# A two-layer hybrid decoder step on one core: earlier releases, a split input load, a moved list swap and reordered rounds

### Which function is being tuned?

```python
def _trunk(x, pos, mem_k, mem_v, past, W):
    for l in range(DEPTH):                       # DEPTH = 2
        h = _rms(x, W['norm_mix'][l])
        if l % 2 == 0:                           # differential attention beside a gated recurrence
            y, k_rows, v_rows, s_new = _ab_mixer(h, pos, l, j, W, past_kv, s0)
        else:                                    # sparse attention over the keys that an indexer picks
            y, k_rows, v_rows, ik_rows = _c_mixer(h, pos, j, W, past_c)
        x = x + y
        x = x + _cross_attn(_rms(x, W['norm_x'][l]), mem_k[l], mem_v[l], W['w_xq'][l], W['w_xo'][l])
        f, conv_state = _conv_ffn(_rms(x, W['norm_ffn'][l]), l, W, ...)
        x = x + f
    return _rms(x, W['norm_final']), stacked

def _ab_mixer(...):
    qa, ka, va, qb, fb, ib, gb = _split(h @ W['w_in_ab'][j], AB_SPLITS)
    o_a = _rms(_diff_attention(...), W['diff_subln'][j]) * (1.0 - lam_init)
    o_b, s_new = _hgrn2(...)                     # s_new is an output too
    o_b = _rms(o_b, W['hgrn_onorm'][j]) * jax.nn.silu(hd(gb))
    y = jnp.concatenate([o_a, o_b], axis=-1) @ W['w_out_ab'][j]

def _dsa_attend(q, iq, iw, q_pos, ik_all, fetch, topk):
    isc = jax.nn.relu(jnp.einsum('bthd,bsd->bths', iqb, ik_all))
    isc = jnp.einsum('bths,bth->bts', isc, iwb)
    top, sel = lax.top_k(isc, topk)              # 128 of the prompt's keys, 256 of a sample's 1032
    ksel, vsel = fetch(sel)
    s = jnp.einsum('btkgd,btjkd->btkgj', qg, ksel) * scale
    p = jax.nn.softmax(jnp.where(jnp.isfinite(top), s, -jnp.inf), axis=-1)
    return jnp.einsum('btkgj,btjkd->btkgd', p, vsel)
```

### What was edited?

The input x is loaded in two passes, the first 512 columns of all rows and then the others, and the transposes wait for their pass. The swap of the two lists goes from GpSimd's queue to SyncE's, ahead of the first c_out weights. The four banks for the recurrence's states are opened one by one. The barrier of all engines before c_out is replaced by waits for what is read. VectorE subtracts the high part of the differential output before the first level's result and not after the fourth, drains for the sample states' store after the second state update and not after ab_diff, and in ab_out makes low parts after the block's residual add. In the sparse layer the rotation of the keys comes after 18 rounds and not 22, and some key copies and weight splits change places.

```diff
@@ -379,7 +379,7 @@
 
 
         first_in = sem("first_in")
-        x_in = [sem(f"x_in{i}") for i in range(NTILE)]
+        x_in = [[sem(f"x_in{e}_{i}") for i in range(NTILE)] for e in range(2)]
         ident_in = sem("ident_in")
         mix_in, gains_in = sem("mix_in"), sem("gains_in")
         pages_in = sem("pages_in")
@@ -621,10 +621,17 @@
             for r in (8, 9):
                 sp.dma_start(L["grow"][r:r + 1, :], A["norm_final"].unsqueeze(0)).then_inc(gains_in, 16)
             sp.dma_start(pt[0:1, :], A["page_table"].rearrange("b n -> (b n)").unsqueeze(0)).then_inc(pages_in, 16)
+            def swap_lists():
+                sp.wait_ge(handoff["lists"], 1)
+                for e in range(2):
+                    sp.dma_start(L["tops_other"][64 * e:64 * e + 64], L["tops"][64 - 64 * e:128 - 64 * e]).then_inc(swapped, 16)
+
             for kind, n in LOADS:
                 if kind == "w":
+                    if n == first_slot["c_out"]:
+                        swap_lists()
                     if n == 1:
-                        sp.wait_ge(x_in[3], 16)
+                        sp.wait_ge(x_in[0][4], 16)
                     load_weights(n)
                     if n == NW - 1:
                         small_operands()
@@ -657,11 +664,6 @@
                     pool.wait_ge(hi_done, n + 1)
                     nc.gpsimd.tensor_tensor(slot_view(WL, NW, n), slot_view(W, NW, n), plain(slot_view(WH, NV, n)),
                                             ALU.subtract).then_inc(lo_pool, 1)
-
-            def swap_lists():
-                pool.wait_ge(handoff["lists"], 1)
-                for e in range(2):
-                    pool.dma_start(L["tops_other"][64 * e:64 * e + 64], L["tops"][64 - 64 * e:128 - 64 * e]).then_inc(swapped, 16)
 
             def sample_states():
 
@@ -723,9 +725,7 @@
                         add_squares(name)
                 if n == first_kc + NC_:
                     a, z = POOL_RUNS[1]
-                    rests(a, z - 3)
-                    swap_lists()
-                    rests(z - 3, z)
+                    rests(a, z)
                 if kind[0] != "m":
                     load_cache(pool, n, 1)
             add_squares("c_out")
@@ -899,7 +899,7 @@
 
             def turn_inputs(e):
                 for i, (c0, rows) in enumerate(COLS):
-                    pe.wait_ge(x_in[i], 16)
+                    pe.wait_ge(x_in[e][i], 16)
                     tr_unit("A", [(c * 128, L["x_tok"][0:rows, i, (4 * e + c) * 128:(4 * e + c + 1) * 128]) for c in range(4)])
 
             turn_inputs(0)
@@ -1160,8 +1160,9 @@
             pe.wait_ge(handoff["diff_lo"], 1)
             diff_block(0)
             wait_tr()
-            held = [open_bank("D") for _ in range(4)]
+            held = []
             for i in range(4):
+                held.append(open_bank("D"))
                 for e in range(H):
                     ins = mm(bank(held[i])[:, e * 128:e * 128 + 128], KD[:, i, e, :], ib[:, i, e * 128:e * 128 + 128],
                              start=True, stop=True)
@@ -1695,9 +1696,15 @@
                 cs_turn(p)
             pe.wait_ge(handoff["p_copied"], DP + 4 * (NB // 2) - 1)
             cp_values(4 * (NB // 2) - 1, last)
-            barrier()
+            wait_tr()
             tj.use(6, 7)
-            project_features("c_out", oX_c, "D")
+            pj.align(NBANK, 3)
+
+            def pair_ready(k):
+                if k == 6:
+                    pe.wait_ge(handoff["p_copied"], DP + 4 * (NB // 2))
+
+            project_features("c_out", oX_c, "D", pair_ready)
             cross_and_ffn(1, "c_out")
             turn_back(1)
             mean_by_token("down11")
@@ -1852,9 +1859,11 @@
                     if after:
                         after(b)
 
-            for i in range(4):
-                act.dma_start(L["x_tok"][:, i, :], A["x_prompt"][0, i * 128:i * 128 + 128, :]).then_inc(x_in[i], 16)
-            act.dma_start(L["x_tok"][0:64, 4, :], A["x_sample"].rearrange("b t d -> (b t) d")).then_inc(x_in[4], 16)
+            for e in range(2):
+                half = slice(512 * e, 512 * e + 512)
+                for i in range(4):
+                    act.dma_start(L["x_tok"][:, i, half], A["x_prompt"][0, i * 128:i * 128 + 128, half]).then_inc(x_in[e][i], 16)
+                act.dma_start(L["x_tok"][0:64, 4, half], A["x_sample"].rearrange("b t d -> (b t) d")[:, half]).then_inc(x_in[e][4], 16)
             tj.use(5, 6, 7)
             tr("D")
 
@@ -2027,12 +2036,11 @@
             act.wait_ge(handoff["decay_d"], len(LEVELS))
             fn(L["QK2"], L["QK2"], ACT.Exp).then_inc(handoff["decay_e"], 1)
             fn(L["B"], L["B"], ACT.Exp).then_inc(handoff["decay_e"], 1)
+            S["slot"] += 16
+            ahead(S["slot"] + 1)
             keys_and_values(3)
-            S["slot"] += 16
             for i in range(4):
                 tr_copy("A", L["KD"][:, i, :, :], view=lambda t: t.rearrange("p (h k) -> p h k", h=H))
-                if i == 1:
-                    ahead(S["slot"] + 1)
             tr_copy("A", L["KDs"], view=lambda t: t[:, 0:256].rearrange("p (e k) -> p e k", e=2))
             ahead(S["slot"] + 3)
 
@@ -2358,8 +2366,8 @@
                 cp_turned(a)
                 if more:
                     cs_keys(1, range(1), "DA")
+                cp_turned(a + 1)
                 cp_exp(a + 2)
-                cp_turned(a + 1)
                 if more:
                     cs_keys(1, range(1, 2), "DA")
                 cp_exp(a + 3)
@@ -2369,8 +2377,10 @@
                 if more:
                     cs_exp(p + 1)
                 tr("D")
-            barrier()
             tj.use(6, 7)
+            pj.align(NBANK, 3)
+            act.wait_ge(stores, 16 * S["stores"])
+            act.wait_ge(handoff["p_out"], DP + 4 * (NB // 2))
             fetch_memory(1)
             residual("c_out")
             cross_and_ffn(1)
@@ -2414,6 +2424,13 @@
                     yield b
                 ahead(min(S["slot"] + 3, end))
 
+            def blocks_late(name):
+
+                for b in ORDER[name]:
+                    yield b
+                    S["slot"] += len(b)
+                    ahead(S["slot"] + 2)
+
             def pass_by(name, units, between=None, end=len(stream)):
 
                 for b, _ in enumerate(blocks(name, end)):
@@ -2494,10 +2511,10 @@
                 dve.wait_ge(handoff["mem_root"], l + 1)
                 v_.reciprocal(mem_rs, mem_sd).then_inc(handoff["mem_rstd"], 1)
 
-            def residual(name, after=None):
+            def residual(name, after=None, late=False):
 
                 pj.align(3)
-                for b, _ in enumerate(blocks(name)):
+                for b, _ in enumerate((blocks_late if late else blocks)(name)):
                     both = xT[:, 2 * b:2 * b + 2, :]
                     v_.tensor_tensor(both, both, pair(), ALU.add).then_inc(proj_dve, 3)
                     if name in NORMS:
@@ -2812,15 +2829,14 @@
             pass_by("b_values", 5)
             dve.wait_ge(proj_done, pj.uses(len(pj.who)))
             decays(2)
+            dve.wait_ge(handoff["diff_hi"], 1)
+            v_.tensor_tensor(oL_ab[0], oT[:, 0:4, :], plain(xL[:, 4:8, :]), ALU.subtract).then_inc(handoff["diff_lo"], 1)
             attend_level(0, LEVELS[0])
             for n in range(2, len(LEVELS)):
                 if n + 1 < len(LEVELS):
                     decays(n + 1)
                 product(n)
                 attend_level(n - 1, LEVELS[n - 1])
-                if n == 4:
-                    dve.wait_ge(handoff["diff_hi"], 1)
-                    v_.tensor_tensor(oL_ab[0], oT[:, 0:4, :], plain(xL[:, 4:8, :]), ALU.subtract).then_inc(handoff["diff_lo"], 1)
 
             dve.wait_ge(handoff["qk_used"], len(LEVELS) - 1)
             KS = L["QK2"]
@@ -2917,6 +2933,7 @@
             rooted(1)
             ruled(0)
             new_states(1)
+            dve.drain().then_inc(handoff["states"], 1)
             gated(3)
             rooted(2)
             o_rest(0)
@@ -2935,8 +2952,7 @@
             o_rest(4)
             diff_block(3)
             S["slot"] += 4
-            dve.drain().then_inc(handoff["states"], 1)
-            residual("ab_out")
+            residual("ab_out", late=True)
 
             def cross_and_ffn(l):
                 pj.align(3)
@@ -3257,13 +3273,13 @@
                 if n:
                     dve.wait_ge(handoff["cq_rot"], n)
                 rotate_tiles("c_tm", (i0, i1), rows, 0, 8, 128, rope16, 16, "cq_rot")
-            largest(6, 22)
+            largest(6, 18)
             dve.wait_ge(proj_act, pj.count("A", units[2][-1] + 1))
             dve.wait_ge(handoff["cq_rot"], 3)
             rotate_tiles("c_tm", (0, 4), 128, 1024, 2, 128, rope16, 16, "ck_rot")
             dve.wait_ge(handoff["ck_rot"], 1)
             rotate_tiles("c_tm", (4, 5), 64, 1024, 2, 128, rope16, 16, "ck_rot")
-            largest(22, 32).then_inc(handoff["lists"], 1)
```

(15 more changed lines are left out.)

### What did one profiled run look like?

How to read it: one execution, slowest core, us unless ns; L and a number is a source line. 1 busy time by engine, 2 the same in 40 slices (tenths; PEclk the granted TensorE clock), 3 DMA queues, 4 the chain that set the end, 5 groups by cost and what they waited for, 6 DMA issues and landing times.

```text
span 2254.0 us, 37291 instructions
## 1 busy us (share of the span) xinstructions
PE 2109.1 (94%) x15230; PEld 1890.5 (84%) x15230; DVE 1233.9 (55%) x2035; ACT 708.7 (31%) x1085; POOL 270.5 (12%) x243
## 2 busy tenths in 40 slices
PE   8988899899989999999998998888998999999997
PEld 6756698788968999999996576668986999999996
DVE  4456466855443566436644799663533466625652
ACT  5244434322231322212234325342322322212222
POOL 0022003430000100000003235320100100000001
PEclk9999999989999999999999999998999999999998
DMA  5377324323353222222224124642343222222221
GB/s 188 115 236 254 123 75 125 110 71 122 131 178 110 82 78 83 85 81 79 80 77 126 49 79 168 198 132 75 128 156 133 75 76 84 85 83 77 85 72 59
DMA packets 220860, 249.26 MB, mean 111 GB/s; under 512 B 18498, under 2 KB 175436, under 8 KB 220486
## 3 DMA queue, kind: packets, MB, share of 16 engines
q1 hardware_dynamic: 199162, 196.22, 27.4%
q0 software_dynamic: 9936, 28.78, 4.0%
q10 hardware_dynamic: 11592, 21.88, 2.8%
HBM read 233.63 MB, written 13.00 MB: 109 GB/s over the span
## 4 chain that ended last, share of the span: by engine, by line
PE 76%; DVE 13%; issue 3%; ACT 3%; DMA 2%; SPq 1%; POOL 0%; PEld 0%; PEldq 0%; DVEq 0%; POOLq 0%; ACTq 0%
PE PS L832 52%; PE PS L810 5%; PE PS L892 5%; PE PS L1264 1%; PE PS L1279 1%; DVE arena L3218 1%; DVE arena L3216 1%; DVE arena L3251 1%; DVE arena L3248 1%; DVE stat L2543 1%; PE PS L1113 1%; DMA C<-in_cache_diff_k 1%; PE PS L1586 1%; DVE arena L2450 1%; PE PS L1143 1%
## 5 line engine op out<-in xcount | busy, mean ns | idle before, releaser
L832 PE MATMUL PS<-xr_r,WH 128*128 128x288 f32 (+2 forms) x1920 | 570.7, 297 | 1.6 <-POOL W_r L658 1.6
L832 PE MATMUL PS<-hT_r,WH 128*128 128x288 f32 (+2 forms) x1856 | 551.1, 297 | 4.9 <-issue 2.2
L832 PE MATMUL PS<-hT_r,W_r 128*128 128x288 f32 (+2 forms) x1856 | 550.2, 296 | 0.0
L2407 DVE TENSOR_TENSOR W_r<-W,WH 128x1024 fp32r<-128x1024 f32 (+1 forms) x219 | 283.8, 1317 | 363.7 <-ACT WH L1722 362.8
L832 PE MATMUL PS<-arena_r,WH 128*128 128x224 f32 (+2 forms) x1920 | 439.9, 298 | 1.5 <-issue 1.5
L1722 ACT ACTIVATE WH<-W 128x1024 fp32r<-128x1024 f32 (+1 forms) x262 | 266.3, 1034 | 492.2 <-PE PS L832 312.1
L832 PEld LDWEIGHTS PS<-xr_r,WH 128*128 128x128 f32 x1920 | 363.4, 189 | 2.3 <-issue 2.3
L832 PEld LDWEIGHTS PS<-hT_r,WH 128*128 128x128 f32 x1856 | 350.3, 189 | 7.6 <-issue 6.4
L832 PEld LDWEIGHTS PS<-hT_r,W_r 128*128 128x128 f32 x1856 | 350.2, 189 | 0.0
L832 PEld LDWEIGHTS PS<-arena_r,WH 128*128 128x128 f32 x1920 | 326.8, 190 | 2.6 <-issue 2.6
L832 PE MATMUL PS<-arena_r,W_r 128*128 128x288 f32 (+2 forms) x704 | 208.7, 296 | 0.0
(11 more groups left out here) (439 smaller groups left out, 3075.6 us busy)
## 6 DMA issues: line engine op xcount, KB each, us to landing
W<-in_w_ffn_in SPq DMA_DIRECT2D x176, 256.0 KB, 3.3
W<-in_w_ffn_out SPq DMA_DIRECT2D x40, 512.0 KB, 3.4
W<-in_w_in_ab SPq DMA_DIRECT2D x28, 512.0 KB, 3.7
C<-in_cache_mem_k SPq DMA_DIRECT2D x10, 1024.0 KB, 8.2
C<-in_cache_diff_k POOLq DMA_DIRECT2D x32, 256.0 KB, 4.1
C<-in_cache_diff_k SPq DMA_DIRECT2D x32, 256.0 KB, 3.7
C<-in_cache_diff_v POOLq DMA_DIRECT2D x32, 256.0 KB, 4.9
C<-in_cache_diff_v SPq DMA_DIRECT2D x32, 256.0 KB, 4.6
```

The source lines that it names most:

```text
L832: ins = mm(o, w[:, k, c * 128:c * 128 + 128], v(k0 + k)[:, t0:t1], start=opens and first and k == 0 and e == 0, stop=last and k == nk - 1 ...
L2407: v_.tensor_tensor(slot_view(WL, NW, n), slot_view(W, NW, n), plain(slot_view(WH, NV, n)), ALU.subtract).then_inc(lo_done, 1)
```

### How long did it take before?

| what | value |
|---|---|
| median of 3 runs | 2245.79 us |
| the profiled execution | 2255.73 us, span 2254.0 us |
| TensorE matmul | 2109.1 us busy (94%), 15230 instructions |
| VectorE, ScalarE, GpSimd | 1233.9 us (55%), 708.7 us (31%), 270.5 us (12%) |
| mean granted TensorE clock | 0.971 of full speed |
| TensorE before the first recurrence product (L1166) | waits 1.6 us for VectorE's residual add (L2850) |
| TensorE before the first block of ab_diff (L832) | waits 1.6 us for GpSimd's split (L658) |
| VectorE before L2797 at 397.7 and 407.6 us | idle 2.37 and 2.13 us |
| list swap of the sparse layer | issued by GpSimd at 1407.2 us; VectorE goes on at 1410.6 us and ends the selection at 1423.1 us |

### What did the forecast say?

TensorE, busy 94% of the span, was taken to bound the kernel. Terms of 3 + 5 + 3 + 2 + 2.5 + 4 + 2 gave 21.5 us, taken as 18 for new waits: 2228 us, range 2218 to 2239.

### Faster or slower?

Run time went down by 1.3%.

The changed kernel takes 2215.18 us (median of 4 runs, 2212.36 to 2221.73) beside 2245.13 us before, 30 us less; the ratio is 0.9872, 95% interval 0.9847 to 0.9896. The forecast was 2228 us with a range from 2218. Timed again later in a second series, the two kernels stood at 2221.08 and 2249.0 us, 28 us apart, a ratio of 0.9881 (0.9856 to 0.9905); this second median lies inside the range.

The account below looks back on a forecast made before the run.

Parts of the forecast that it names:

- new waits at the next engine: Whole kernel: some of the summed 21.5 us would be lost to such waits, so 18 us were taken.
- 1.5 us behind one gap: ab_out projection: about 1.5 us of slow clock behind the 3.4 us wait, counted within that term's 5 us.
- a fraction behind another: Key transposes: the 2.7 us wait ends together with its clock, counted as 3 us.
- The differential split in the recurrence levels: Recurrence levels: VectorE's 4.25 us split moved forward ends TensorE's 5.8 us wait, part reappearing earlier; 3 us.
- The state store: ab_out projection: store starts some 20 us sooner, so TensorE's 3.4 us wait goes, with slow clock behind it; 5 us.
- Key rotation and list swap: Sparse stage: earlier rotation ends the 2.7 us wait, 3 us; swap ends a 3.5 us wait but delays selection, 2 us.
- The reordered rounds: Reordered rounds: 2 us gained, given as an estimate.
- The barrier ahead of c_out: Start of c_out: removing the barrier gains 2 us.
- The input in two passes: Input load: the halved input gains 2 us, given as an estimate.
- Lazy banks and the first ab_diff slot: Lazy bank opening and earlier split of the first ab_diff slot: two waits of 1.6 us, 2.5 us together.

Follow-up runs that it names:

- the second trace: The changed kernel itself, nothing altered, run and profiled again on the chip of the other runs; 2221.08 us, ratio 0.9881, profiled span 2212.7 us.

### Why was the forecast too small?

The forecast was faster by 18 us, 2228 us in a range from 2218 to 2239; 2215.2 us were measured. The direction held. The step that failed is the last one, from the single gains to the time. The gains came to 21.5 us, and 3.5 were taken off for "new waits at the next engine". TensorE's clock stood in the sum only as 1.5 us behind one gap and a fraction behind another. The runs show 22.4 us at equal clock (time multiplied by the mean granted clock of each run, 2189.1 to 2166.7), with nothing to take off, and another 7 us from the mean granted clock, 0.9739 before over 16 runs and 0.9768 after over 8. So of the 11.4 us between the 18 forecast and the 29.4 between the plain means, 7 are the clock, 3.5 the deduction and 0.9 the gains themselves. That the gains came so near is partly luck: one was put far too low and others too high, as below.

The main cause of the measured 30 us: TensorE bounds the kernel, and its waits fell from 144.9 to 125.0 us, by the earlier state store, the reordered sparse stage and the moved split above all; and it ran more of its matmuls at 2.4 GHz. That the removed waits raised the clock is likely but not shown for each. With the state store late again TensorE idled 134.7 us and the mean clock fell to 0.9747; with the c_out barrier back it was 128.8 us and 0.9768; but with the old sparse stage it was 133.1 us, and the clock stayed at 0.9768.

The terms, each against the price at equal clock of putting it back (the standard errors are 0.9 to 2.5 us, so only the store's and the sparse stage's are well clear of nothing, and the waits in the traces say more than the small prices):

- **The differential split in the recurrence levels, 3 us forecast.** With the split back where it was the kernel took 3.4 us more (standard error 2.2), and its trace 8.1 us more in the levels. The size is open between the 3.4 and the 5.8 us of the wait; the mechanism was wrong. The forecast let part of the 5.8 us wait reappear since the split would meet too little idle time of VectorE. The 5.8 us went whole, because the split had cost more than its own 4.3 us: it pushed the two products behind it onto GpSimd's weight splits, where they took 3.40 and 3.36 us, and they take 1.22 each now. The 2.2 us wait that appeared one place earlier also stands there with the split put back: a VectorE product starts 0.07 us after a GpSimd weight split and takes 3.54 us, where it takes 1.35 alone.
- **The state store, 5 us.** Released late again it cost 6.0, with ScalarE standing 14.85 us for the store. The term held.
- **Key rotation and list swap, 3 + 2 us.** TensorE's waits of 2.7 and 3.5 us all but went, and with them the half clock behind them: its way to the first sample scores got 9.7 us shorter. There it met a new wait of 6.2 us, for the end of VectorE's selection, whose 32 rounds did not get shorter. This stretch fell from 40.0 to 36.5 us: 3.5, not 5. The swap sits behind twelve key loads in SyncE's queue, goes out 2.1 us after the lists are ready, and takes 5.7 us where it took 3.4; VectorE idles 7.8 us for it (4.3 before). But GpSimd's three weight splits, which stood behind the swap, had stretched VectorE's next step to 4.95 us, and it takes 0.42 now, so the selection ends 1.0 us sooner after the lists and not later. The forecast had the delay and not this gain.
- **The reordered rounds, 2 us, "an estimate".** The largest miss of a single term: 5.2 us of TensorE's waits inside the four rounds (14.7 with the sparse stage as before, 9.5 in the changed kernel). They were in the trace before as small waits for key copies, softmax steps and transposed probabilities, 0.2 to 2.2 us each, and had not been added up. The whole sparse stage put back cost 9.9 us (standard error 2.1) beside the 7 forecast for keys, swap and rounds; 1.25 of it is a wait at c_out's start, and the rest is not shown.
- **The barrier ahead of c_out, 2 us.** Put back it cost 2.1 (standard error 2.5), but only 1.07 us as a wait; the other half of the 2.1 us gap seems to go with VectorE's last weight split of 1.22 us, taken out of the tail (with the old splits and no barrier the wait was 1.25).
- **The input in two passes, 2 us.** In one pass again the kernel took 3.5 more at equal clock (standard error 1.2), and by its median of 2217.45 us could not be told from the changed one; the first projection matmul started 2.5 us later.
- **Lazy banks and the first ab_diff slot, 2.5 us.** Their waits of 1.6 us each became 0.4 and 0.8 by the trace; neither was put back alone.

**The deduction of 3.5 us.** New waits did come: 2.2 us in the levels, 6.2 at the sample scores, and 3.7 more at one place of the indexer (5.0 beside 1.3; 2.8 in the second trace), where ScalarE waits for weights whose loads stand behind 24 page loads in SyncE's queue (25.85 us before, 25.86 after). But the first two had been counted inside their terms already, so taking them off again in the sum was double. The five prices add to 24.9 us beside 22.4 for the whole, within their errors (single runs of one kernel at equal clock lie up to 12.7 us apart).

**The clock.** From ab_diff to the end of ab_out the granted clock rose from 0.91 to 0.95, and the same matmuls took 4.9 us less beside 5.4 us less waiting; the forecast had 1.5 us there for the clock. The Trainium skill, "TensorE: Matmul & The Clock Gate", Part 1, has two clock levels and sets them by how busy TensorE has been, with a timing that varies from run to run. The two traces of the same program are in keeping with that, 0.975 and 0.979, 7.4 us apart with idle times 1.3 us apart.

**The range.** Its lower end was 2218 us, and the changed kernel itself spread over 2212 to 2225 us in 8 runs, so on which side of the end a median of four falls is partly chance: 2215.2 us the first time, 2221.1 the second. The three runs of before that the forecast knew lay within 3 us; the profiled execution, which it knew too, took 10 us more and could have warned of the spread.

### What carries over to other kernels?

Where TensorE is the bound, price a removed wait by the wait and by the clock of the matmuls behind it, and add up the many small waits of a repeated round before calling it 2 us. Before a stage is shortened, look for the engine whose fixed work ends it: here VectorE's selection, which gave back 6.2 of the 9.7 us that TensorE had gained. When an instruction is moved, look also at what it pushed against: a split of 4.3 us had cost 4.3 more in the two products behind it. Multiply each run's time by its mean granted clock before comparing kernels that differ by less than 1%, and remember that this hides what the change gave through the clock.

### What did the hardware show?

- VectorE and GpSimd excluded each other for whole instructions: a product of 1.35 us took 3.54 when it started 0.07 us after a GpSimd subtraction of 2.39 us, and the subtraction took 3.38 when it started 0.21 us after the product. A small VectorE subtraction (128x255) took 4.95 and 5.62 us beside a row of GpSimd splits, and 0.42 or 0.43 in the six traces without them. The Trainium skill, "SBUF — State Buffer", Who interferes with whom, states this as an exclusive lock for a VectorE instruction with two SBUF inputs, with the issue order deciding who blocks; both orders are in the traces above.
- One unchanged program moved by 24 us with its clock (2237.49 to 2261.32 us over 16 runs, mean granted clock 0.979 to 0.969), and at equal clock its two ends were the same to 0.7 us.
- Page loads, each with a read of its page number into a register ahead of it, left SyncE's queue 1.08 us apart (25.86 us for 24), and four weight loads with fixed addresses 0.52 us apart (2.06 us). The load itself was no slower, 0.36 us for a page and 0.37 for weights where one stands alone; that the register read fills the rest is not shown.
